# Two fused transformer blocks on one core: fewer in-order waits in the delta rule, the norms and at the stage fences

### What is the reference?

```python
def rmsnorm(x, g):                       # first block ends in rmsnorm(x, norm_final),
    y = x * rsqrt(mean(x * x) + EPS)     # the second begins with rmsnorm_2(x, norm1_g)
    return y * g
...
def gated_delta_rule(q, k, v, g, beta):  # 8 heads of width 64, in chunks
    G = jnp.cumsum(gc, axis=-1)
    decay = jnp.exp(where(incl, G[..., :, None] - G[..., None, :], -jnp.inf))
    kk = jnp.einsum("bhnid,bhnjd->bhnij", kc, kc)
    a_mat = jnp.where(strict, bc[..., :, None] * kk * decay, 0.0) + jnp.eye(CHUNK_2)
    sol = lax.linalg.triangular_solve(a_mat, rhs, left_side=True, lower=True, unit_diagonal=True)
    qk = jnp.einsum("bhnid,bhnjd->bhnij", qc, kc) * decay
    ...                                  # scan over the chunks: state, o
...
h = rmsnorm_2(x, norm1_g)
parts = split_cols(h @ w_in)             # projections of the second block
o_a = gated_delta_rule(aq, ak, av, g, beta)
o_b = dsa_attention(bq, bk, bv, iq, ik, iw)
gate_a, gate_b = sigmoid(parts["gate_a"] + ...), sigmoid(parts["gate_b"] + ...)
```

### What does the change do?

1. Between two projections TensorE waits for the fences only behind the first unit of the new one. Ahead of that unit it waits for the last store from the unit's bank, and for the operand's parts (`bank_left`, `pair_due`, `stage_begins`). Six projections begin so.
2. The norm of two gains (`TokenScaleOfTwo`): ScalarE makes two sets of squares, with and without the gain, VectorE adds up each over the 8 chunks, and TensorE only sums over partitions, 8 matmuls one column wide in place of 32 two columns wide. They stand at piece 24, the broadcast of the scale at piece 35 (before: 10 and 26). The four projections that begin with a norm get 6 banks, and the norms' sums move to banks 6 and 7.
3. Sparse attention: a batch's output products stand one step later, and ahead of the next scores; the 11 turns at the start stand behind the first unit, one per piece. In the projection before, TensorE takes no other work before piece 18.
4. Delta rule: the next sums wait until the products have been read, no longer until N is made; the second batch of the first chunk has its own banks and exponentials; the identity is taken off inside N, so that the first inverse is one product with a signed mask in place of a product and a subtraction; N is turned at the last level, not at the fifth.

```diff
@@ Project
     def follow_on(self, following):
         self.next, following.ahead = following, 1
+        if following.plan[0]["j"].fresh is not None or following.pair_due is not None:
+            following.earlier = self
+
+    def bank_left(self, pe, bank):
+        old = self.earlier
+        last = max(m for m in range(len(old.units)) if m % old.BANKS == bank)
+        on, count = old.units[last][:2]
+        pe.wait_ge(self.core.unit_stored[on], old.stored0[on] + count)
...
+            if m == 0 and self.earlier:
+                self.bank_left(pe, bank)
+                if self.pair_due is not None:
+                    pe.wait_ge(core.pair_made, self.pair_due)
...
                 if c == j.kc - 1:
                     mm.then_inc(core.unit_ready, 1)
-                self.aside("pe", pe, self.pieces_before(k, u) + c + 1)
+                    if m == 0 and self.earlier:
+                        core.begin(pe, self.stage_begins)
+                if m or c == j.kc - 1 or not self.earlier:
+                    self.aside("pe", pe, self.pieces_before(k, u) + c + 1)
@@ TokenScaleOfTwo
         for c in range(DC):
             act.activation(self.sq[:, c, :], self.src[:, c, :], ACT.Square).then_inc(squares, 1)
+        for c in range(DC):
+            act.activation(self.sq_gained[:, c, :], self.src[:, c, :], ACT.Square, scale=self.gain[:, c:c + 1])\
+                .then_inc(squares, 1)
...
-            for t in range(NT):
-                for c in range(DC):
-                    if t == 0:
-                        pe.wait_ge(squares, self.n_squares + c + 1)
-                    mm = core.nc.tensor.matmul(core.ps[:, 4, 2 * t:2 * t + 2], self.sq[:, c, t * P:(t + 1) * P],
-                                               self.moving[:, c, :], start=c == 0, stop=c == DC - 1)
+            pe.wait_ge(squares, self.n_squares + 2 * DC + 2)
+            for n, sq in enumerate((self.sq, self.sq_gained)):
+                for t in range(NT):
+                    mm = core.nc.tensor.matmul(core.ps[:, 6, n * NT + t:n * NT + t + 1], sq[:, 0, t * P:(t + 1) * P],
+                                               core.ones[:, 0:1], start=True, stop=True)
...
+        for n, sq in enumerate((self.sq, self.sq_gained)):
+            for first in (0, 4):
+                dve.wait_ge(squares, self.n_squares + DC * n + first + 4)
+                dve.tensor_tensor(sq[:, first:first + 2, :], sq[:, first:first + 2, :], sq[:, first + 2:first + 4, :],
+                                  ALU.add)
+            dve.drain()
+            dve.tensor_tensor(sq[:, 0:2, :], sq[:, 0:2, :], sq[:, 4:6, :], ALU.add)
+            dve.drain()
+            ins = dve.tensor_tensor(sq[:, 0, :], sq[:, 0, :], sq[:, 1, :], ALU.add)
...
-            PLACES = (10, 26, 34, 40, 44) + tuple(range(48, 48 + 8 * (DC + 1), 8))
+            PLACES = (24, 35, 36, 40, 44) + tuple(range(48, 48 + 8 * (DC + 1), 8))
@@ sparse attention (probs_tensor; table of costs)
-                if 3 <= b < NB + 3:                  # behind scores and turns
-                    m = b - 3
+                if b >= 4:                           # ahead of them
+                    m = b - 4
...
+            pieces = 2 * 8 * DC
+            rest = sum(cost[len(FS):])
+            cost[0:len(FS)] = [n * rest / (pieces - DC - len(FS) + 1) for n in [DC] + [1] * (len(FS) - 1)]
@@ delta_tensor
                 def sums_of(n):
-                    if n:
-                        pe.wait_ge(n_made, n)
-                        pe.wait_ge(qk_made, n)
+                    if n == 1:
+                        pe.wait_ge(decays, 2)
+                    elif n:
+                        pe.wait_ge(prods_read, n)
...
-                    pe.wait_ge(decays, 2 * n + 2)
+                    pe.wait_ge(decays, 2 * max(n, 1) + 2)
+                    banks = first_bank if n == 1 else start_bank
...
                 sums_of(0)
-                prep_tensor(pe, range(8))
+                prep_tensor(pe, range(4))
+                sums_of(1)
+                prep_tensor(pe, range(4, 8))
                 pe.wait_ge(t_copied, 8)
                 products_of(0)
-                core.keep_clock(6, 3)
-                sums_of(1)
                 products_of(1)
                 prep_tensor(pe, range(8, 12))
+                pe.wait_ge(t_copied, 12)
+                core.keep_clock(6, 2)
                 turn_n(0)
...
                             level_y(c, l, h)
                             if l > 1:
                                 turn_x(c, l - 1, h)
+                        if l == LAST and c + 1 < NT:
+                            turn_n(c + 1)
...
-                            elif l == 5:
-                                turn_n(c + 1)
@@ delta_scalar
                 def decays_of(n):
-                    if n:
-                        act.wait_ge(n_made, n)
-                        act.wait_ge(qk_made, n)
+                    if n > 1:
+                        act.wait_ge(qk_made, n - 1 if n == 2 else n)
...
-                            elif l == 5:
+                            elif l == LAST:
                                 copy_turned(c + 1)
@@ delta_vector
-                    dve.tensor_tensor(N[h], N[h], bb, ALU.mult).then_inc(n_made, 1)
+                    for r in range(B4):
+                        ins = dve.scalar_tensor_tensor(out=N[h][:, r, :], in0=N[h][:, r, :],
+                                                       scalar=beta[:, c, 2 * r + h:2 * r + h + 1], in1=core.ident,
+                                                       op0=ALU.mult, op1=ALU.subtract)
+                    ins.then_inc(n_made, 1)
...
-                        dve.tensor_tensor(X[c % 2][h], N[h], over(levels[:, 0, :]), ALU.mult)
-                    dve.drain()
-                    for h in range(2):
-                        dve.tensor_tensor(X[c % 2][h], over(core.ident), X[c % 2][h], ALU.subtract).then_inc(x_start, 1)
+                        dve.tensor_tensor(X[c % 2][h], N[h], over(levels[:, 0, :]), ALU.mult).then_inc(x_start, 1)
...
-                        dve.tensor_tensor(XT[c % 2][h], NTr[c % 2][h], over(levelsT[:, 0, :]), ALU.mult)
-                    dve.drain()
-                    for h in range(2):
-                        dve.tensor_tensor(XT[c % 2][h], over(core.ident), XT[c % 2][h], ALU.subtract).then_inc(x_start, 1)
+                        dve.tensor_tensor(XT[c % 2][h], NTr[c % 2][h], over(levelsT[:, 0, :]), ALU.mult).then_inc(x_start, 1)
@@ program
-                if name != "sp":
+                if name == "pe" and "project" in st and st["project"].earlier:
+                    st["project"].stage_begins = n
+                elif name != "sp":
                     core.begin(eng, n)
```

More of the change, by code:

```diff
@@ L223, with __init__ @@
 class Beside:
-    def __init__(self, steps, costs=None, at=None, **engines):
-        self.steps, self.engines, self.at = steps, engines, at
+    def __init__(self, steps, costs=None, at=None, first=None, **engines):
+        self.steps, self.engines, self.at, self.first = steps, engines, at, first or {}
         self.done = dict.fromkeys(engines, 0)
@@ L235, in due @@
     def due(self, name, part, total):
+        if part < self.first.get(name, 0):
+            return 0
         if self.at:
@@ L259, in __init__ @@
         self.next, self.ahead, self.source_ahead, self.begun = None, 0, False, 0
+        self.earlier, self.stage_begins = None, None
+        self.pair_due = None
         self.third_early, self.pending = False, None
@@ L660, in tensor @@
             for t in range(NT):
-                mm = core.nc.tensor.matmul(core.ps[:, 4, t:t + 1], self.sq[:, 0, t * P:(t + 1) * P], core.ones[:, 0:1],
+                mm = core.nc.tensor.matmul(core.ps[:, 6, t:t + 1], self.sq[:, 0, t * P:(t + 1) * P], core.ones[:, 0:1],
                                            start=True, stop=True)
@@ L665, in tensor @@
             pe.wait_ge(var_ready, self.n_var + 2)
-            core.nc.tensor.matmul(core.ps[:, 5, :], core.ones, self.diag.rearrange("p t n -> p (t n)"),
+            core.nc.tensor.matmul(core.ps[:, 7, :], core.ones, self.diag.rearrange("p t n -> p (t n)"),
                                   start=True, stop=True).then_inc(summed, 1)
@@ L682, in vector @@
         dve.wait_ge(summed, self.n_summed + 1)
-        dve.tensor_scalar(v, core.ps[:, 4, 0:NT], 1.0 / D, EPS, ALU.mult, ALU.add).then_inc(var_ready, 1)
+        dve.tensor_scalar(v, core.ps[:, 6, 0:NT], 1.0 / D, EPS, ALU.mult, ALU.add).then_inc(var_ready, 1)
         dve.wait_ge(root_ready, self.n_root + 1)
@@ L688, in vector, with __init__ @@
         dve.wait_ge(summed, self.n_summed + 2)
-        dve.tensor_copy(self.scale, core.ps[:, 5, :])
+        dve.tensor_copy(self.scale, core.ps[:, 7, :])
         dve.drain()
 class TokenScaleOfTwo:
[L698 to L701, removed]
+    def __init__(self, core, src, gain, sq, sq_gained, scale, diag, one, both, small):
```

(87 more changed lines are left out.)

3 lines of the change are left out of this document (removed).

### What does the profiler show before the change?

One profiled execution on the slowest core, in us unless ns is written; L12 is line 12 of the kernel. 1 busy time (PEld: TensorE's weight loads), 2 busy tenths in 40 slices (PEclk: granted clock), 3 DMA queues, 4 the chain that ended last, 5 costly groups with the idle time before them and its releaser, 6 DMA issues.

```text
span 2331.2 us, 32550 instructions
## 1 busy us (share of the span) xinstructions
PE 2213.8 (95%) x12005; PEld 1858.1 (80%) x12005; DVE 1401.4 (60%) x2174; ACT 1080.8 (46%) x1863; POOL 346.5 (15%) x431
## 2 busy tenths in 40 slices
PE   7999999999999999999999999999989999989997
PEld 6888788888888888688888888987768887857774
DVE  6756446777777655653343445658646657466665
ACT  4455536666667434532232324654333345345652
POOL 1000001211111000000000001952324440011001
PEclk9999999999999999999999989999999999999999
DMA  5313332322223522232232224032010005369995
GB/s 201 114 60 39 90 97 74 89 63 75 61 62 131 187 86 90 93 99 98 91 107 92 95 69 127 19 118 66 25 46 1 1 27 191 147 238 407 417 405 192
DMA packets 169179, 273.23 MB, mean 117 GB/s; under 512 B 9865, under 2 KB 142297, under 8 KB 159193
## 3 DMA queue, kind: packets, MB, share of 16 engines
q1 hardware_dynamic: 164585, 255.22, 32.5%
q0 software_dynamic: 4464, 16.25, 1.9%
HBM read 240.00 MB, written 31.46 MB: 116 GB/s over the span
## 4 chain that ended last, share of the span: by engine, by line
PE 81%; DVE 6%; ACT 5%; DVEq 3%; issue 2%; POOL 1%; DMA 1%; POOLq 1%; ACTq 0%; SPq 0%
PE ps L184 20%; PE ps L186 19%; PE ps L185 19%; PE ps L3804 3%; PE ps L3219 1%; ACT pair L372 1%; PE ps L3202 1%; PE ps L1166 1%; PE ps L1703 1%; PE ps L1725 1%; PE ps L3768 1%; PE ps L2800 1%; PE ps L3170 1%; DVE pair L378 1%; ACT pair L1771 1%
## 5 line engine op out<-in xcount | busy, mean ns | idle before, releaser
L186 PE MATMUL ps<-pair,pair 128*128 128x512 f32 (+1 forms) x2216 | 798.4, 360 | 0.0
L184 PE MATMUL ps<-pair,pair 128*128 128x512 f32 (+1 forms) x1960 | 726.0, 370 | 22.6 <-POOLq L173 6.8
L185 PE MATMUL ps<-pair,pair 128*128 128x512 f32 (+1 forms) x1960 | 725.0, 370 | 0.0
L186 PEld LDWEIGHTS ps<-pair,pair 128*128 128x128 f32 x2216 | 422.1, 190 | 63.0
L184 PEld LDWEIGHTS ps<-pair,pair 128*128 128x128 f32 x1960 | 374.7, 191 | 81.5 <-issue 28.3
L185 PEld LDWEIGHTS ps<-pair,pair 128*128 128x128 f32 x1960 | 374.2, 191 | 63.5 <-issue 7.5
L378 DVE TENSOR_TENSOR pair<-ring,pair 128x2048 fp32r<-128x2048 f32 x95 | 218.7, 2302 | 163.2 <-ACT pair L372 163.0
L372 ACT ACTIVATE pair<-ring 128x2048 fp32r<-128x2048 f32 x102 | 194.8, 1910 | 215.6 <-PE ps L186 206.4
L1937 DVE SCALAR_TENSOR_TENSOR arena<-arena 128x512 f32<-128x512 f32 x128 | 98.0, 766 | 21.5 <-issue 12.2
L184 PE MATMUL ps<-pair,ring_rounded 128*128 128x512 f32 x256 | 102.1, 399 | 3.3 <-DVE ring_rounded L1925 2.2
L184 PE MATMUL ps<-part,pair 128*128 128x512 f32 x256 | 101.0, 395 | 0.5 <-POOLq L173 0.5
(11 more groups left out here) (556 smaller groups left out, 3834.8 us busy)
## 6 DMA issues: line engine op xcount, KB each, us to landing
ring<-in_w_in SPq DMA_DIRECT2D x54, 1024.0 KB, 6.5
arena<-in_w_exp_down SPq DMA_DIRECT2D x23, 1024.0 KB, 10.8
ring<-in_w_up SPq DMA_DIRECT2D x16, 1024.0 KB, 5.6
ring<-in_w_down SPq DMA_DIRECT2D x16, 1024.0 KB, 5.2
ring<-in_w_exp_gate SPq DMA_DIRECT2D x16, 1024.0 KB, 8.7
ring<-in_w_exp_up SPq DMA_DIRECT2D x16, 1024.0 KB, 10.9
expert_results<-arena SPq DMA_DIRECT2D x22, 512.0 KB, 11.4
ring<-in_w_in SPq DMA_DIRECT2D x16, 512.0 KB, 6.0
```

The lines of the kernel that those rows point to most:

```text
L184: nc.tensor.matmul(out, lhs[1], rhs[0], start=start, stop=False)
L185: nc.tensor.matmul(out, lhs[0], rhs[1], start=False, stop=False)
L186: return nc.tensor.matmul(out, lhs[0], rhs[0], start=False, stop=stop)
```

### How fast was the old version?

| | |
|---|---|
| median of three runs | 2330.27 us (2327.22 to 2330.62) |
| profiled execution, time | 2332.92 us |
| its span | 2331.2 us |
| PE busy | 2213.8 us (95%) |
| PEld, DVE, ACT, POOL busy | 80%, 60%, 46%, 15% |
| chain that ended last, by engine | PE 81%, DVE 6%, ACT 5% |

### What was predicted before the run?

The prediction took TensorE, busy in 95% of the span, to bound the kernel where the change acts. Gains of 12, 10, 5 and 10 us make 37, less about 4 for moved waits: 33 us, so 2297 us, range 2286 to 2311.

### What happened to the run time?

The edit saved 1.2% of the run time.

The changed kernel takes 2301.97 us (four runs, 2298.28 to 2305.79) against 2330.44 us before; the ratio is 0.9879, 95% interval 0.9863 to 0.9896. It is 28.5 us faster.

A forecast was written before the change was run, and what follows sets the result against it.

The forecast's parts named there:

- the largest term: Norm of two gains, second block: shorter matmul time, full speed behind it and no wait for the scale save 12 us.
- fences: Projection starts: most waits on GpSimd's drain, 7.3 us, hide behind a first unit and the clock holds; 10 us.
- delta rule: Delta rule stage: part of the waits for N and the first inverse comes back, set-up saves more; 10 us.
- attention: Sparse attention: the waits for the stored output, 6.3 us, mostly go; 5 us.
- the moved waits: Whole kernel: waits that move to stores or VectorE take about 4 us off the summed gains.
- the longer sums on VectorE end in time: Norm of two gains: VectorE's sums should end before piece 24, so TensorE loses its wait for the scale; within 12 us.
- The fear that the narrow instructions and the moved turn delay every chunk: Delta rule, with late norm sums: inverses delayed several us, all gains eaten, about 2335 us; slower by over 0.2%: chance 0.02.

### Why was the prediction right: the main cause, and the terms one by one?

The forecast was 2297 us, 2286 to 2311, made up of four gains of 12, 10, 5 and 10 us less about 4 for waits that move elsewhere. The time is 2302 us against 2330, so direction, range and the largest term held; the terms behind it were sized wrongly, two too large and one too small. That the total is only 5 us off is in part luck: fences and delta rule gave about 11 us less than counted, norm and attention about 4 us more, and the moved waits for which 4 us were taken off show up within these terms, in cross attention and at the update of X.

**Main cause: the sums of the norm in front of the second block.** Forecast 12 us, for the narrow matmuls, the low clock behind them and the wait for the scale. Before, 32 matmuls two columns wide (64 records) held TensorE for 9.27 us, the matmuls behind them stood 0.43 us apart instead of 0.23, and the scale was 2.2 us late. With eight matmuls one column wide behind sums on VectorE they take 1.85 us, the clock holds, and the wait is gone. The forecast counted about 1 us for the eight matmuls; they are 16 records of 0.12 us each. With the two-wide sums put back alone the kernel took 2315.5 us: 13.5 of the 28.5 us. Its runs spread from 2312.0 to 2319.7 us; in the traces this stretch took 85.6 us against 73.8, which puts 11.8 us down to the sums themselves. The step that the longer sums on VectorE end in time held as well, but barely: the last of them starts at 1352.09 us and the matmuls at 1352.93.

```profile
1352.09 0.69 DVE L763 TENSOR_TENSOR arena<-arena 128x512 f32<-128x512 f32 x1
```

The window of the norm before had a mean granted clock of 0.83 over 40 us, in the changed kernel 1.00. The fall came behind matmuls that follow each other without a wait, only two columns wide. The Trainium skill ("TensorE: Matmul & The Clock Gate", "HAM oscillation — how this bites in real kernels") describes waits for DMA between bursts of matmuls as what sends the engine to half clock; this trace adds a case without them.

**Sparse attention: under-sized.** The step that the waits for the stored output, 6.3 us, mostly go was right, but it counted 5 us and no clock. With the output products put back alone the kernel took 2309.8 us, 7.9 above the changed one. The waits came back as 7.0 us instead of 1.5, and the granted clock from the first scores to the stage's end was 0.96 instead of 1.00; three other runs that leave this stage unchanged had 0.97 to 0.99 there, so not all of that clock is this step's.

**Fences: over-sized by about half.** The step was that 10 us of waits and low clock hide behind a first unit. With all fences ahead again the kernel took 2307.0 us, 5.1 above. Ahead of the gates a wait of 2.70 us and low clock behind it, about 4 us together, came back, ahead of the second block's norm 1.5 us. But in cross attention the earlier start gave 1.6 us back: TensorE came to the norm's sums 1.4 us before the squares were added up, at an unchanged piece, and the granted clock from 888 to 903 us fell from 1.00 to 0.89. The two windows, before and changed (length, busy time and count of PE, PEld, DVE, ACT and POOL, then TensorE's granted clock, DMA share, GB/s):

```profile
888.00:903.00 15.00, 14.99 (x68) 11.86 (x67) 10.54 (x18) 4.54 (x7) 0.00 (x0) 1.00 0.17 61
```

```profile
888.00:903.00 15.00, 13.63 (x58) 10.93 (x57) 10.13 (x19) 5.79 (x10) 0.00 (x0) 0.89 0.22 70
```

The other three of the six projections that begin so were not told apart.

**Delta rule: over-sized, 10 us against 4.2.** The step said that of the waits for N, 4.8 and 5.1 us, part comes back because VectorE becomes the limit. It named the mechanism and missed what it costs. The last step of N was one instruction, of 1.36 us beside a busy GpSimd; the four narrow ones take up to 2.53 us, and VectorE's update of X, the inverse in the making, stands behind them. The old instruction in the kernel before:

```profile
1775.67 1.36 DVE L3377 TENSOR_TENSOR ring<-ring,arena 128x512 f32<-128x512 f32 x1
```

The turn that used to run in this gap has moved to the last level. So TensorE's wait for the update of X grew from 0.9 to 12.3 us, 3.4 at the longest, its clock fell behind it, and the second and third chunk take 50.2 and 48.7 us where they took 48.6 and 47.5; only the set-up and first chunk are shorter, 65.9 us against 72.9. With the narrow instructions moved behind the update (and one drain less per batch) the two chunks took 44.8 us each and the kernel 2291.3 us, 10.7 under the changed one. With only the turn moved back they took 47.8 and 46.4 us and the kernel 2298.1 us.

The fear that the narrow instructions and the moved turn delay every chunk was thus real. It cost the two middle chunks 2.8 us against the kernel before, and the whole stage 14.5 us against the same kernel with N finished later, not the 30 us that would have eaten all gains.

The undone parts add up: 13.5 + 7.9 + 5.1 us by the times and 4.2 us by the traces make 30.7, against 28.5 us measured and 31.2 in the profiled spans. The difference is within what the runs of one kernel differ (2298.28 to 2305.79), so the sum is no finer check than that. Not tested apart were the parts of the set-up's 7.0 us, the new places and the six banks, the attention's turns behind the first unit, and the spared drain.

### What carries over to other kernels?

Ask of every wait on a busy TensorE what its clock does behind it: here a gap of 3.4 us cost the eight matmuls that followed almost double their time (2.05 us, against 1.13 behind a gap of 0.8), and narrow matmuls did the same without any gap. Before an instruction on an in-order engine is split into several, look at what stands behind it in that queue; if its result is needed late, put it behind the work that the bottleneck waits for. When a wait is taken from one engine's queue, keep some work in the gap that remains, and look for the next wait that the earlier start runs into.

### What was not expected of the hardware?

The recovery of the clock differs between kernels that have the same instructions in a stretch. At a place that the change does not touch, the window of the kernel before and that of the changed kernel read

```profile
735.00:745.00 10.00, 10.00 (x45) 8.28 (x44) 9.19 (x14) 6.01 (x13) 0.00 (x0) 0.89 0.86 365
```

```profile
735.00:745.00 10.00, 10.00 (x39) 8.11 (x37) 8.11 (x12) 4.79 (x7) 0.00 (x0) 0.74 0.82 347
```

TensorE is busy throughout in both, and the granted clock is 0.89 and 0.74: 45 matmuls against 39 in the same time. What decides it stays open: the kernel with the fences ahead again had 0.88 there, the one with the output products behind the scores again 0.74. A stretch whose difference is a few us can therefore come from elsewhere than its own code; the gates' stretch took 161.0, 162.6, 163.6 and 165.3 us in four kernels that have the same code there, and the changed kernel has the shortest of them.

VectorE's product of N and its decay (128x512) takes 0.69 us while GpSimd is idle and 1.59 us while GpSimd runs its masks; four narrow ones (128x128) together take 2.53 us beside it, and 1.13 to 1.54 us where they stood behind the update.
